# The last norm's products with its weights go to GpSimd, and ScalarE scales two of four output tiles

### What is the reference?

```python
def rms_norm(x, g):
    xf = x.astype(jnp.float32)
    y = xf * lax.rsqrt(jnp.mean(xf * xf, axis=-1, keepdims=True) + RMS_EPS)
    return (y * g.astype(jnp.float32)).astype(x.dtype)
...
    h = h + hierarchical_moe(rms_norm(h, norm_ffn[l]), ...)
return rms_norm(h, norm_final)
```

### What was edited?

GpSimd makes the four products `h * gain_fin`, each as soon as its tile is combined; VectorE makes none. ScalarE scales tile 2 as well as tile 0. VectorE scales tile 1 and the two halves of tile 3, the halves from GpSimd's product. The stores of tile 3 are issued ahead of that of tile 2.

```diff
-        OUT_PARTS = [(t, 0, D) for t in range(NT - 1)] + [(NT - 1, 0, HALF), (NT - 1, HALF, D)]
+        OUT_PARTS = [(0, 0, D), (1, 0, D), (3, 0, HALF), (3, HALF, D), (2, 0, D)]
...
             for n, (t, lo, hi) in enumerate(OUT_PARTS):
-                if t == 0:
-                    sp.wait_ge(scaled_out, 1)
+                if t in (0, 2):
+                    sp.wait_ge(scaled_out, 1 + t // 2)
                 else:
                     sp.wait_ge(out_ready, n)
...
             with pool.Else():
                 pool.nop()
+            for t in range(NT):
+                pool.wait_ge(combined, t + 1)
+                pool.tensor_tensor(out=yg[1][t], in0=h[:, t, :], in1=gain_fin, op=ALU.mult).then_inc(gained, 1)
...
                 act.activation(ureg[:, 0:D], h[:, t, :], ACT.Square, scale=1 / 32, accum_out=ss_o[:, t:t + 1]).then_inc(o_squared, 1)
-                if t == 1:
-                    act.wait_ge(gained, 1)
-                    act.wait_ge(o_rstd, 1)
-                    act.activation(yg[0][0], yg[1][0], ACT.Copy, scale=rs_z[:, 0:1]).then_inc(scaled_out, 1)
+                if t % 2:
+                    act.wait_ge(gained, t)
+                    act.wait_ge(o_rstd, 1 + t // 2)
+                    act.activation(yg[0][t - 1], yg[1][t - 1], ACT.Copy, scale=rs_z[:, t - 1:t]).then_inc(scaled_out, 1)
...
-            def times_gain(t):
-                tt(yg[1][t], h[:, t, :], gain_fin, ALU.mult).then_inc(gained, 1)
-
...
             add_turned(0)
-            times_gain(0)
             add_turned(1)
-            times_gain(1)
             final_rstd(0)
             add_turned(2)
             add_turned(3)
             dve.wait_ge(gained, 2)
             scaled_part(1, 0, D)
-            times_gain(2)
             final_rstd(1)
-            dve.wait_ge(gained, 3)
-            scaled_part(2, 0, D)
-            for t, lo, hi in OUT_PARTS[3:]:
-                V.scalar_tensor_tensor(out=yg[0][t][:, lo:hi], in0=h[:, t, lo:hi], scalar=rs_z[:, t:t + 1], in1=gain_fin[:, lo:hi],
-                                       op0=ALU.mult, op1=ALU.mult).then_inc(out_ready, 1)
+            dve.wait_ge(gained, 4)
+            for t, lo, hi in OUT_PARTS[2:4]:
+                scaled_part(t, lo, hi)
```

### What did one profiled run look like?

The page is one execution under the profiler, slowest core; times in us unless marked ns, Lnnn a source line. Parts: engine busy times, 40 slices in busy tenths (PEclk is TensorE's granted clock), DMA queues, the critical chain, the costliest instruction groups (busy, mean ns, idle before and its releaser), DMA issues.

```text
span 827.0 us, 9681 instructions
## 1 busy us (share of the span) xinstructions
PE 773.8 (94%) x3866; PEld 605.9 (73%) x3866; DVE 604.3 (73%) x826; ACT 430.2 (52%) x477; POOL 102.5 (12%) x154
## 2 busy tenths in 40 slices
PE   2999999999999999989999965899999999999994
PEld 2588987889988888878768854577777777777763
DVE  4899999955465492642557456689998899888967
ACT  5654634222474230244443231587778787878842
POOL 5000110110000000000010002107301010110560
PEclk9999999999999999999999975999999999999998
DMA  9605145946786424322030583699999999999982
GB/s 249 210 20 180 35 135 127 122 151 217 243 305 252 155 92 164 114 90 103 0 103 1 223 308 137 223 385 362 320 376 390 380 399 398 400 397 400 379 160 103
DMA packets 44815, 182.05 MB, mean 220 GB/s; under 512 B 8513, under 2 KB 12673, under 8 KB 38305
## 3 DMA queue, kind: packets, MB, share of 16 engines
q1 hardware_dynamic: 36496, 155.46, 52.5%
q0 software_dynamic: 6672, 20.83, 9.0%
q10 hardware_dynamic: 1600, 5.13, 1.6%
HBM read 167.39 MB, written 17.95 MB: 224 GB/s over the span
## 4 chain that ended last, share of the span: by engine, by line
PE 85%; DMA 6%; DVE 4%; ACT 3%; issue 1%; SPq 0%; DVEq 0%; POOLq 0%
PE bank L1711 80%; PE bank L1714 5%; DMA slot<-in_exp_w_dram 3%; DMA slot<-in_glu_w_dram 2%; DVE slot_r L1065 1%; DMA hreg<-in_x_dram 1%; DMA greg<-z_d,idx_first 1%; DVE areg L1065 1%; DVE areg_r L1065 1%; ACT slot_r L735 0%; ACT memreg L835 0%; ACT ureg L939 0%; DVE greg L1065 0%; DVE hreg L1065 0%; ACT greg_r L900 0%
## 5 line engine op out<-in xcount | busy, mean ns | idle before, releaser
L1711 PE MATMUL bank<-slot_r 128*128 128x512 f32 (+1 forms) x672 | 206.5, 371 | 0.2 <-DVE slot_r L1065 0.2
L1711 PE MATMUL bank<-slot_r,greg_r 128*96 128x512 f32 (+1 forms) x416 | 154.4, 396 | 0.0
L1711 PEld LDWEIGHTS bank<-slot_r 128*128 128x128 f32 x672 | 122.1, 188 | 22.4 <-DVE slot_r L1065 0.6
L1065 DVE TENSOR_TENSOR slot_r<-slot,kvreg_r 128x2048 fp32r<-128x2048 f32 x48 | 109.5, 2285 | 20.3 <-ACT kvreg_r L930 20.1
L1065 DVE TENSOR_TENSOR slot_r<-slot,ureg_r 128x2048 fp32r<-128x2048 f32 x48 | 109.2, 2284 | 9.2 <-ACT ureg_r L930 8.5
L930 ACT ACTIVATE kvreg_r<-slot 128x2048 fp32r<-128x2048 f32 x48 | 91.6, 1914 | 18.0 <-PE bank L1711 16.6
L930 ACT ACTIVATE ureg_r<-slot 128x2048 fp32r<-128x2048 f32 x48 | 91.8, 1915 | 16.7 <-PE bank L1711 14.1
L1711 PEld LDWEIGHTS bank<-slot_r,greg_r 128*96 128x96 f32 (+1 forms) x416 | 72.0, 174 | 24.2 <-issue 0.5
L1711 PE MATMUL bank<-kvreg_r,greg_r 128*96 128x512 f32 x256 | 85.9, 407 | 2.5 <-DVE greg_r L1065 2.5
L1065 DVE TENSOR_TENSOR slot_r<-slot,slot_r 128x2048 fp32r<-128x2048 f32 x35 | 78.6, 2286 | 12.9 <-ACT slot_r L735 10.0
L1711 PE MATMUL bank<-ureg_r,greg_r 128*96 128x512 f32 x256 | 83.2, 396 | 0.0
(11 more groups left out here) (277 smaller groups left out, 1212.1 us busy)
## 6 DMA issues: line engine op xcount, KB each, us to landing
slot<-in_exp_w_dram SPq DMA_DIRECT2D x48, 2048.0 KB, 18.4
slot<-in_w_in_dram SPq DMA_DIRECT2D x6, 2048.0 KB, 9.2
slot<-in_x_wkv_dram SPq DMA_DIRECT2D x4, 2048.0 KB, 11.1
y_d<-greg ACTq DMA_DIRECT2D x13, 384.0 KB, 10.5
gate_d<-greg POOLq DMA_DIRECT2D x16, 256.0 KB, 3.8
greg<-gate_d SPq DMA_DIRECT2D x2, 2048.0 KB, 7.3
slot<-in_w_out_dram SPq DMA_DIRECT2D x2, 2048.0 KB, 10.2
slot<-in_x_wq_dram SPq DMA_DIRECT2D x2, 2048.0 KB, 10.1
```

Source lines behind the costliest of these rows:

```text
L1065: return V.tensor_tensor(out=o_, in0=a, in1=b, op=op)
L1711: return nc.tensor.matmul(o_, lhsT=l_, rhs=r_, start=first, stop=last)
```

### How long did it take before?

| what | before |
|---|---|
| median of 3 runs | 829.24 us |
| profiled execution, its own time | 829.03 us |
| its span in the trace | 827.0 us |
| PE / DVE / ACT / POOL busy, share of the span | 94% / 73% / 52% / 12% |
| last slice of 40: PE, DVE, ACT, POOL, in tenths | 4, 7, 2, 0 |

### What happened to the run time?

New time over old: 1.0035, so close to no change.

The changed kernel takes 832.67 us (median, 831.33 to 834.92) against 829.89 us for the kernel before: a ratio of 1.0035, 95% interval 1.0025 to 1.0046, or 2.8 us slower. These medians are of 11 executions of each kernel; the experiments are compared with 830.25 us, the median of 23 executions of the kernel before. The interval shows the changed kernel slower, but it reaches down to 0.25%, so it is not certain that the loss is over 0.3%. The changed kernel's profiled execution took 833.75 us, with a span of 832.0 us. The profiled execution of the kernel before was one of its quicker ones (829.03 us). In the trace after, VectorE ends the additions of tile 0 at 810.92 us, 2.2 us later than before. That gap is there long before the changed instructions: VectorE's addition to `greg` that stands at 704.18 us before stands at 707.19 after, and the same addition at 775.43 stands at 777.67.

The account below looks back on a forecast made before the run. VectorE was taken to set the pace after 810 us. Holds by GpSimd's products put the last scaling at 826.2 against 823.9 us, 2.3 to 3 us later; forecast 831.9 us, 8 in 10 between 827.7 and 833.4.

Parts of the forecast that it names:

- The forecast of slower, 831.9 us: Whole kernel: GpSimd's products hold VectorE up at the end; slower by over 0.3% had chance 0.49.
- its sum: Final stretch: chain of roots, additions, products and scalings up to ScalarE's tile at 826.2 against 823.9 us.
- "to 3": Upper end of the delay stated for the last scaling, 2.3 to 3 us later.
- three holds: Final stretch: GpSimd's products of tiles 1, 2 and 3 hold the first root, tile 1's scaling and the second root.
- The first root was to be held 1.1 us: First root, ready at 812.7 us, waits for GpSimd's product of tile 1 (811.4 to 813.7), 1.1 us.
- The scaling of tile 1 was to wait for tile 2's product: VectorE's scaling of tile 1 starts when GpSimd ends at 819.7 us and takes 0.75, to 820.5.
- The second root was to be held until tile 3's product ends: Second root waits for GpSimd's product until 822.7 us, then takes 2.33, to 825.1.
- estimated at 2.3 us: Length of one GpSimd product of 1024 columns; by columns up to 2.7 us, estimated at 2.3.
- the 0.9 us of scaling: Behind the second root: ScalarE scales tile 2 (1.15 us, alongside), saving about 0.9 us more of scaling.
- The other part of the forecast gain, 0.6 us: Before the second root: VectorE's third product, 1.22 us, outlasts the last square and delays the root by about 0.6 us.
- the last term of the sum, the 3.1 us behind the last scaling: End of the kernel: the last store is issued as the last scaling ends, 3.1 us before the end.
- this sign: GpSimd row beside 4.5 us of VectorE additions took 6.04 us against mean 2.97, read as engines holding each other up.

### Why was the prediction right, and where a step of it was off?

**The main cause.** The kernel became 2.8 us slower because GpSimd's products and VectorE's operations on SBUF operands hold each other up. A VectorE operation that reads and writes only SBUF and is due while a GpSimd product of 2.4 us runs gets on only when that product ends: the first step of each of the two last reciprocal square roots ("roots" from here on), 0.16 to 0.17 us long before, takes 1.22 and 2.30 us and ends with the product. With those roots' operands placed so that no step reads two SBUF tensors or goes from SBUF to SBUF, and GpSimd's products kept, the kernel took 829.85 us beside 830.25 for the kernel before (ratio 1.0001, 0.9992 to 1.001), where the changed kernel took 832.67. The held steps were short again; the rows of that run's trace account for 1.9 of the 2.8 us regained, and where the rest was gained is open. With idle GpSimd products added to the kernel before, which nobody waited for, it took 835.72 (830.25 without them). With the products back on VectorE and the rest of the change kept it took 830.1, and all held rows were short again.

**The forecast of slower, 831.9 us, held** (832.67 measured). It was given little more weight than its opposite: 0.49 for slower by over 0.3%, 0.46 for within 0.3%. The forecast lies 2.7 us above the 829.24 us it started from, while its sum gives 2.3; "to 3" has no term behind it. So that it came so near to the measured 2.8 us is in part luck. It chained up three holds, and all three are in the trace after, counted with the lengths of the rows:

- The first root was to be held 1.1 us. Its first step grew by 1.22 - 0.17 = 1.05 us.
- The scaling of tile 1 was to wait for tile 2's product. It grew from 0.75 to 1.63 us, by 0.88.
- The second root was to be held until tile 3's product ends. Its first step grew by 2.30 - 0.16 = 2.14 us.
- Won back were the product of tile 2 on VectorE between the scaling of tile 1 and the root (818.38 to 819.43 before, now nothing: 1.1 us) and 0.9 us of scaling behind the second root (2.1 us before, 828.27 - 827.02 = 1.25 now), 2.0 us together.

This leaves 4.1 - 2.0 = 2.1 us, as the last scaling shows within 0.1 us: it ends 17.4 us after tile 0's additions (VectorE's first ones of the final stretch) and ended 15.2 us after them before. The prediction had 2.3. The wait for the longer products as such cost nothing: the last product ended at 824.83 us, 2.2 us before the scalings of tile 3 that need it could start.

**The order of GpSimd and VectorE was slightly other.** The prediction let the scaling of tile 1 (0.75 us) run alone between two GpSimd products. In the trace it ended at 822.63, 0.5 us after the product before it, and the last GpSimd product took 2.79 us beside 2.36 to 2.40 of the others. GpSimd was held up too. The product itself was estimated at 2.3 us and took 2.4. The estimate called a row of 337 ns for 128 columns the only GpSimd operation on two-dimensional data in the trace; another of the same kind and size took 282 ns, which by columns gives 2.3 us.

**The gain that ScalarE's tile 2 was to bring did not come.** The prediction counted the 0.9 us of scaling that ScalarE takes off VectorE as gain at the end. With the products on VectorE, ScalarE scaling tile 2 and the store of tile 2 last, the last scaling did end 0.7 us sooner, but the kernel took 830.1 beside 830.25 us (ratio 1.0, 0.9992 to 1.0009). The last three stores, 1 MB, fill the DMA engines for about 2.7 us from the first byte on at around 390 GB/s; the end follows from when the first of the three can go. Its first byte moved 14.7 us after tile 0's additions in that kernel as in the kernel before, and 17.5 us after them in the changed kernel, where the second root ends 3.0 us later (16.1 us after tile 0's additions, 13.1 before). The other part of the forecast gain, 0.6 us by which the second root could start sooner without the product in front of it, was never measured without the holds. The effect of the store order is seen behind the last scaling: 3.1 us to the end before, 3.7 with the larger store last. So the last term of the sum, the 3.1 us behind the last scaling, was 0.6 us too small, which with the 2.1 makes 2.7 of the 2.8 us that the two traces differ by at the end (21.1 and 18.3 us from tile 0's additions) and that the times differ by.

**The evidence from the trace before was thin.** One GpSimd row of 6.04 us beside this stretch of VectorE was all there was, a DMA issue and not an elementwise operation:

```profile
792.70 4.47 DVE L1065 TENSOR_TENSOR slot_r<-slot,ureg_r 128x2048 fp32r<-128x2048 f32 x2
```

These are two operations (subtractions in the kernel, not additions), and the 48 operations of this form take 2.28 us each on the mean, so VectorE was not held here. The GpSimd row ended 1.4 us after them (798.58 beside 797.17 us), and the changed kernel repeats it (6.03 us, again ending 1.4 us after them). At most it shows GpSimd waiting for VectorE, while the sum needed VectorE waiting for GpSimd, which this sign did not show. That comes from the runs with idle GpSimd products and with the roots through PSUM.

The Trainium skill, SBUF — State Buffer, "Who interferes with whom", has both kinds that were held: a VectorE instruction with two SBUF inputs contends with a GpSimd one that reads SBUF, and a `tensor_scalar` in a 2-port mode takes the shared pair for its whole length. The traces agree on both: with the idle GpSimd products the two-input product went from 1.22 to 3.36 us, and in the changed kernel the `tensor_scalar` step went from 0.16 to 2.30. That this step ran in such a mode is inferred, as no row names the mode. The prediction cited the first kind only, while the three operations that were held in the changed kernel are `tensor_scalar` rows with one SBUF tensor as input, the second kind. The same section of the Trainium skill also states that a VectorE instruction with at most one SBUF input outside those modes does not contend, and the additions with a PSUM operand (2.61 beside 2.60 us) and the roots through PSUM (0.15 to 0.17 us a step) bear that out. The Trainium skill, GPSIMD Engine Reference, section 3.1, has 4497 ns for a GpSimd `tensor_tensor` add in float32 on 2048 columns. Half of that, 2.2 us, is an estimate for 1024 columns; the rows have 2.4 us for a product.

### What carries over to other kernels?

Before elementwise work goes to GpSimd, look at what VectorE does in the same microseconds, down to its smallest steps: here a 2-column step waited 2.1 us for a product that was itself off the path. Where the work has to be there, give VectorE's critical steps one PSUM operand or result, or put GpSimd's operations where VectorE reads from PSUM. Here neither that (829.85 us) nor taking the work back (830.1) made the kernel faster than it was before (830.25), so in neither form was the move worth anything. At the end of a kernel whose last stores fill the DMA engines, ask when the first piece of that last burst can go: here a last piece that was ready 0.7 us earlier gained nothing, and a first piece that went 2.8 us later cost 2.8 us. That an earlier first piece would gain as much follows from this but was not tried.

### What did the runs show of the hardware that was not expected?

- The hold goes both ways and by who starts first: a VectorE product that started at 810.24 us kept its 1.23 us, and two GpSimd products from 810.29 us on took 6.77 us, where two that nothing holds take 4.8.
- VectorE's steps on 2 columns cost the same with operands in PSUM as in SBUF: 0.15 to 0.17 us, and most start 0.19 to 0.21 us apart. Fifteen such steps, made so that each has an operand or its result in PSUM, took 2.75 us (before, twelve took 2.33).
- In the trace of the kernel with the roots through PSUM, the last store's bytes end near 827.9 us and the span at 829.3, 1.4 us later, where the other traces have 0.9. What these 0.5 us are stays open; they lie behind the last instruction of the compute engines.
